# Moving the row products of a modulation from fixed places in VectorE's order to the start of the weight split

## What was changed

`COND_AT` becomes a list of job numbers: in the first two parts `ada` stands in quarter 1 of the job and `ada2` in quarter 2, in the last part one tile each stands in quarters 0 and 2. The step is taken out of the auxiliary steps and called at the start of VectorE's split of the same quarter of the next job, ahead of the wait for the high half. It waits for TensorE to leave slot q and writes its element-wise result, which nobody reads, to `wlo[:, q]` as 4-byte values in place of a byte buffer `junk`, which is removed. The step that forms the modulation's gain for layer 0 moves from job `gu0` to job `d1[0]`.

```diff
--- before.py
+++ after.py
@@ -33,9 +33,9 @@
 ON_DVE = ((0, 1, 2), (4, 5))
 RING, LEAD = 5, 2
 C2W = 60
-COND_AT = (((2, 3, 0), (3, 3, 1), (4, 3, 1), (5, 2, 0), (6, 3, 0), (7, 3, 0), (8, 2, 0), (9, 3, 1), (13, 3, 1), (14, 2, 1), (15, 2, 1), (16, 1, 1), (17, 0, 1), (19, 0, 0), (20, 2, 1), (22, 2, 1), (24, 2, 1), (26, 2, 1), (28, 1, 1), (29, 1, 1), (30, 2, 1), (34, 1, 1), (35, 0, 1), (36, 2, 0), (38, 1, 1), (39, 2, 1), (40, 2, 1), (42, 3, 0), (43, 3, 1), (44, 2, 1), (45, 3, 0), (53, 1, 0), (54, 1, 0), (55, 1, 0), (56, 2, 0), (61, 3, 0), (63, 3, 0), (64, 2, 1), (68, 3, 0), (69, 3, 0), (70, 3, 0), (72, 1, 0), (73, 3, 0), (75, 0, 1), (76, 0, 1), (78, 1, 0), (79, 1, 0), (80, 1, 0)),
-           ((85, 1, 1), (87, 1, 0), (88, 3, 1), (91, 1, 0), (92, 0, 0), (93, 0, 0), (94, 1, 1), (95, 1, 1), (96, 0, 0), (97, 0, 0), (98, 1, 1), (99, 1, 1), (100, 0, 0), (101, 0, 0), (102, 1, 1), (103, 1, 1)),
-           ((105, 0, 0), (106, 0, 0), (107, 0, 0), (108, 2, 0), (109, 1, 0), (110, 0, 0), (111, 0, 0), (112, 2, 0), (113, 1, 0), (114, 0, 0), (115, 0, 0), (116, 0, 0), (117, 0, 0), (118, 0, 0), (118, 3, 0), (119, 2, 0), (121, 0, 0), (121, 3, 0), (122, 3, 0), (123, 3, 0), (126, 1, 0), (127, 0, 0), (127, 3, 0), (128, 3, 0), (129, 3, 0), (130, 3, 0), (131, 3, 0), (133, 1, 0), (134, 1, 0), (136, 1, 0), (137, 1, 0), (138, 1, 0)))
+COND_AT = ((2, 3, 4, 5, 6, 7, 8, 9, 10, 11, 14, 15, 16, 17, 18, 21, 22, 23, 24, 25, 26, 27, 28, 29, 30, 31, 32, 33, 35, 37, 39, 40, 44, 45, 46, 48, 49, 50, 57, 58, 61, 62, 64, 65, 69, 70, 72, 73),
+           (74, 82, 83, 86, 88, 89, 91, 92, 93, 95, 96, 97, 99, 100, 101, 103),
+           (105, 106, 107, 109, 110, 111, 113, 114, 115, 117, 122, 123, 127, 128, 136, 137))
 EPS = 1e-6
 NEG = -1e30
 MAGIC = 1597463007.0
@@ -256,6 +256,7 @@
     ups += [gate_up(c) for c in range(4, 6)]
     d1 = down(1, ups[2:4], 8)
     mod(d1[0], 0, 0, "mix", "c", "x")
+    mod(d1[0], 1, 0, "mix gain", "c", "x")
     d2 = down(2, ups[4:6], 6)
 
 
@@ -444,7 +445,6 @@
     t_next = prenorm(d1[1], 2, d2[0], 2, 0, "c", 0, "RA", 0, [("ctx_in", None, 0, 16), ("cp_done", j_q0, 1, 1)])
     put(d2[1], 1, "gb", src=("g_final",))
     J, co, wo = mixer(0, "c", t_next, (0, 1, 2))
-    mod(J["gu0"], 0, 0, "mix gain", "c", "x")
 
     fin = Step("final", after={"act": [("res_done", d2[1], 1, 1)], "dve": [("res_done", d2[1], 1, 1)]})
     J["ga0"].aux[2].insert(0, fin)
@@ -494,17 +494,16 @@
     tail = [Step("po", res="x", wait=f2[-1])]
 
 
-    places = [at for part in COND_AT for at in part]
+    places = [(j, 1) for j in COND_AT[0]] + [(j, 1) for j in COND_AT[1]] + [(j, q) for j in COND_AT[2] for q in (0, 2)]
     assert places == sorted(places) and len(places) == LAYERS * 6 * KT
-    for i, (j, q, later) in enumerate(places):
+    for i, (j, q) in enumerate(places):
         l, r = i // (6 * KT), i % (6 * KT)
         p = Step("ada", l=l, r=r, v=0)
         p.lead = LEAD + 1
         jobs[j].aux[q].append(p)
         if l == 0 or r < 2 * KT:
             p.then = [Step("ada2", of=p, l=l, r=r, v=1)]
-            u = 4 * j + q + later
-            jobs[u // NQ].aux[u % NQ] += p.then
+            jobs[j].aux[q + 1] += p.then
 
     count = {}
     frees = dict(cp="cp_done", q="q_cp", kv="kv_cp", res="res_done", gelu="ge_out", glu_a="gl_a", glu_g="gl_th",
@@ -702,7 +701,6 @@
         gsc = sb("gsc", [P, 4, 16])
         st = sb("st", [P, 16, 16])
         den = sb("den", [P, 64])
-        junk = sb("junk", [P, D], mybir.dt.uint8)
         tabT = sb("tabT", [N_BUCKETS, HEADS1])
 
         gps = ctx.enter_context(nc.psum_tensor("gps", [P, 2, 2 * NW], F32))
@@ -1721,14 +1719,15 @@
                 dve.wait_ge(sem["pp_th"], 1)
                 stt(CB[:, :, :], TT[:, :, :], 1.0, CB[:, :, :], ALU.add, ALU.mult).then_inc(sem["cond_in"], 1)
 
-            def ada(p):
+            def ada(p, nxt, q):
 
                 a = p.of or p
                 if a.n == 0:
                     dve.wait_ge(sem["cond_in"], 1)
+                dve.wait_ge(used[q], nxt.i)
                 dve.wait_ge(loaded[a.at % RING], 16 * (a.at // RING + 1))
                 i = MODS[p.l, "xc"[p.v]]
-                stt(junk[:, :], raw[:, a.at % RING].rearrange("p a n -> p (a n)"), 0.5, CB[:, p.v, :],
+                stt(wlo[:, q].rearrange("p a n -> p (a n)"), raw[:, a.at % RING].rearrange("p a n -> p (a n)"), 0.5, CB[:, p.v, :],
                     ALU.mult, ALU.mult, accum_out=modc[:, i, p.r:p.r + 1]).then_inc(sem["ad_sum"], 1)
                 dve.wait_ge(sem["ad_sum"], p.sums)
 
@@ -1960,7 +1959,7 @@
                 stt(olo[:, p.slot, ks, :], tiles(RB[:, half], 4), 0.5, f32(ohi[:, p.slot, ks, :]), ALU.mult,
                     ALU.subtract).then_inc(sem["ln_lo"], 1)
 
-            stages = dict(pn_stat=pn_stat, final=final, po=po, T=T, pp_c=pp_c, ada=ada, ada2=ada, pp=pp, pp2=pp2, toep=toep, ba=ba, ynM=yn_scale, ynL=yn_lo, ma=ma,
+            stages = dict(pn_stat=pn_stat, final=final, po=po, T=T, pp_c=pp_c, pp=pp, pp2=pp2, toep=toep, ba=ba, ynM=yn_scale, ynL=yn_lo, ma=ma,
                           maV=maV, mod=mod, rope=rope, rq=rq, rk=rk, at=at, atR=atR, atL=atL, gv_rms=gv_rms, gv_norm=gv_norm, spatial=spatial,
                           conv=conv, ln_mean=ln_mean, ln_norm=ln_norm, ln_mul=ln_mul, ln_lo=ln_lo)
             LATE = ("conv", "ynM", "rq", "rk", "gv_rms", "gv_norm", "final")
@@ -2112,8 +2111,11 @@
             evacs = dict(res=res_add, gelu=gelu, branch=branch, relu2=relu2, acc=acc, accy=accy, ycp=ycp, cgate=cgate, up=up)
             second = dict(gelu=gelu_out, relu2=relu2_lo, cgate=cgate_silu, up=up_lo, glu_g=glu_g)
 
-            def split(jb, q):
-
+            def split(jb, q, host=None):
+
+                for p in host.aux[q] if host else []:
+                    if p.kind in ("ada", "ada2"):
+                        ada(p, jb, q)
                 dve.wait_ge(hi_done[q], jb.i + 1)
                 tt(part(wlo, jb, q), raw_part(jb, q), f32(part(whi, jb, q)), ALU.subtract).then_inc(lo_done[q], 1)
 
@@ -2137,7 +2139,7 @@
                         wait(dve, *jb.after.get("dve", []))
                         evacs[jb.evac](jb, psum_job(jb))
                     if nxt:
-                        split(nxt, q)
+                        split(nxt, q, jb)
                     if jb.halved:
                         if q in (0, NQ - 1):
                             half_lo(jb, int(q > 0))
```

## The program it belongs to

```python
for l in range(DEPTH_2):
    mod = (jax.nn.silu(c) @ ada_w[l] + ada_b[l])[:, None, :]
    sh1, sc1, g1, sh2, sc2, g2 = jnp.split(mod, 6, axis=-1)
    modc = jax.nn.silu(c_ctx) @ ada_w[l] + ada_b[l]
    shc1, scc1, gc1, shc2, scc2, gc2 = jnp.split(modc, 6, axis=-1)
    h = modulate(rms_norm(x, mix_pre_g[l]), sh1, sc1)
    hc = modulate(rms_norm(xc, mix_pre_g[l]), shc1, scc1)
    ...            # attention, gated MLP, convolution, merged into y
    x = x + g1 * rms_norm(y, mix_post_g[l])
    h2 = modulate(rms_norm(x, ffn_pre_g[l]), sh2, sc2)
    x = x + g2 * rms_norm(sq_relu_mlp(h2, w_ff1[l], w_ff2[l]), ffn_post_g[l])
    if not last:
        ...        # the same for the context stream xc, with shc1 ... gc2
```

## Baseline

| | |
|---|---|
| median of 3 runs | 2074.0 us (2073.14 to 2076.85) |
| the profiled execution | 2073.14 us, span 2071.3 us |
| TensorE busy | 1982.4 us (96%) |
| VectorE busy | 1679.1 us (81%) |
| ScalarE busy | 1113.7 us (54%) |
| DMA | 404.65 MB, mean 195 GB/s |

### One profiled run, no edit

One profiled execution on the slowest core, in us unless ns is written; L12 is line 12 of the kernel. 1 busy time (PEld: TensorE's weight loads), 2 busy tenths in 40 slices (PEclk: granted clock), 3 DMA queues, 4 the chain that ended last, 5 costly groups with the idle time before them and its releaser, 6 DMA issues.

```text
span 2071.3 us, 29703 instructions
## 1 busy us (share of the span) xinstructions
PE 1982.4 (96%) x11317; PEld 1692.7 (82%) x11317; DVE 1679.1 (81%) x2616; ACT 1113.7 (54%) x1529; POOL 111.5 (5%) x217
## 2 busy tenths in 40 slices
PE   7999979999989999999999999999999999998998
PEld 6877879989878778888777888888888887787886
DVE  5888678888978987988988888977888889876665
ACT  5555444455574365566436654554665664365553
POOL 3000000000004000001300000000000013000000
PEclk9999989999999999999999999999999999999999
DMA  8546466667666655655656667777666566654653
GB/s 264 191 125 205 157 205 204 193 206 250 195 140 202 205 185 191 193 153 177 206 170 192 211 218 247 238 244 239 229 221 197 154 192 204 193 176 130 210 179 121
DMA packets 196718, 404.65 MB, mean 195 GB/s; under 512 B 15815, under 2 KB 18067, under 8 KB 196576
## 3 DMA queue, kind: packets, MB, share of 16 engines
q1 hardware_dynamic: 187888, 387.50, 59.9%
q0 software_dynamic: 8688, 15.25, 2.5%
HBM read 396.74 MB, written 1.10 MB: 192 GB/s over the span
## 4 chain that ended last, share of the span: by engine, by line
PE 73%; DVE 13%; ACT 7%; issue 4%; DMA 2%; DVEq 0%; ACTq 0%
PE gps L1189 13%; PE gps L1191 13%; PE gps L1190 13%; PE gps L1213 8%; PE gps L1196 5%; PE gps L1198 5%; PE gps L1197 5%; PE gps L1215 4%; DVE wlo L2118 3%; ACT whi L1586 2%; PE aps L1125 2%; PE gps L1173 2%; DVE Yc L1934 2%; PE aps L971 1%; PE aps L1097 1%
## 5 line engine op out<-in xcount | busy, mean ns | idle before, releaser
L2118 DVE TENSOR_TENSOR wlo<-raw,whi 128x1024 fp32r<-128x1024 f32 (+1 forms) x648 | 760.2, 1185 | 248.8 <-ACT whi L1586 246.2
L1586 ACT ACTIVATE whi<-raw 128x1024 fp32r<-128x1024 f32 (+1 forms) x648 | 660.4, 1027 | 538.0 <-PE gps L1191 376.8
L1189 PE MATMUL gps<-whi,both 128*128 128x512 f32 x1624 | 649.1, 400 | 9.5 <-DVE wlo L2118 9.5
L1191 PE MATMUL gps<-whi,both 128*128 128x512 f32 x1624 | 634.2, 391 | 0.0
L1190 PE MATMUL gps<-wlo,both 128*128 128x512 f32 x1624 | 633.9, 390 | 0.0
L1189 PEld LDWEIGHTS gps<-whi,both 128*128 128x128 f32 x1624 | 305.8, 188 | 82.7 <-DVE wlo L2118 14.8
L1191 PEld LDWEIGHTS gps<-whi,both 128*128 128x128 f32 x1624 | 305.4, 188 | 65.5
L1190 PEld LDWEIGHTS gps<-wlo,both 128*128 128x128 f32 x1624 | 306.0, 188 | 60.8
L1196 PE MATMUL gps<-both,whi 128*128 128x256 f32 x960 | 276.0, 288 | 2.5 <-DVE wlo L2118 2.5
L1197 PE MATMUL gps<-both,whi 128*128 128x256 f32 x960 | 271.5, 283 | 0.0
L1198 PE MATMUL gps<-both,wlo 128*128 128x256 f32 x960 | 271.5, 283 | 0.0
(11 more groups left out here) (306 smaller groups left out, 1746.3 us busy)
## 6 DMA issues: line engine op xcount, KB each, us to landing
raw<-w_in SPq DMA_DIRECT2D x232, 512.0 KB, 4.3
raw<-w_ff SPq DMA_DIRECT2D x192, 512.0 KB, 4.6
raw<-ada_wT SPq DMA_DIRECT2D x96, 512.0 KB, 4.4
raw<-w_attn_o SPq DMA_DIRECT2D x24, 512.0 KB, 4.3
raw<-w_gmlp_o SPq DMA_DIRECT2D x24, 512.0 KB, 4.0
raw<-w_conv_o SPq DMA_DIRECT2D x24, 512.0 KB, 4.3
raw<-w_out SPq DMA_DIRECT2D x24, 512.0 KB, 4.7
raw<-w_gate SPq DMA_DIRECT2D x20, 512.0 KB, 4.6
```

The source lines that it names most:

```text
L1189: mm(om, ah, whi[:, q, i, :], start=first, stop=False)
L1191: t = mm(om, al, whi[:, q, i, :], start=False, stop=last)
L1586: A_(part(whi, jb, q), raw_part(jb, q), ACT.Copy).then_inc(hi_done[q], 1)
L2118: tt(part(wlo, jb, q), raw_part(jb, q), f32(part(whi, jb, q)), ALU.subtract).then_inc(lo_done[q], 1)
```

## Forecast, written ahead of the run

The prediction took TensorE to bound the kernel, busy 1982.4 of 2071.3 us. Its terms, 4 us for attention plus 2 us for the norm minus 1 us for filled waits, gave 5 us more: 2079 us, range 2066 to 2095 us.

## Timing with the edit

Change in run time: +1.6%.

The changed kernel takes 2108.4 us (2104.3 to 2112.3) against 2074.1 us: a ratio of 1.016, interval 1.0139 to 1.018, or 34 us slower. The profiled execution has a span of 2102.1 us, 30.8 us longer.

The account below looks back on a forecast made before the run.

Parts of the forecast that it names:

- The direction: Whole kernel: slower was given a chance of 0.48, faster 0.25, and within 0.2% 0.27.
- With four slots the delay of the low halves is hidden: Low halves of the weights, behind the moved products: four slots hide their delay, so nothing was counted.
- A low half comes at most 1.30 - 1.03 = 0.27 us later: VectorE's split, where it was idle: product starts with ScalarE's copy, delaying the low half at most 0.27 us.
- Twelve products stand in the context stream's attention: Between softmax steps, second and third quarters: twelve products replace about six; half of 7.8 us reaches TensorE, about 4 us.
- Two pairs stand ahead of the first norm on the path: Output projection, jobs 10 and 11, where none stood: one or two products late, counted as 2 us.
- Filling waits for the high half gives back 1 us: VectorE's waits for the high half, 246.2 us idle in 252 waits: filling them returns about 1 us.

## Afterwards

### Why the prediction was wrong

The forecast was 2079 us with a range of 2066 to 2095 us; the kernel takes 2108.4 us, 34.3 us more than before in place of 5. The direction held; the size was off by a factor of seven. The step that failed is the one that counted nothing for the low halves coming later. The largest single cause of the longer time is that products now stand between the low halves which TensorE needs at once, in the MLPs' halved jobs: 14.0 us.

1. **With four slots the delay of the low halves is hidden, and nothing is counted for it.** This step failed. In a halved job of the MLPs TensorE does half of the output columns over all four weight slots, then the other half. 28 of the 160 products stand in such jobs, and with those alone issued early again the kernel took 2094.4 us, 14.0 us less. The waits of before were rightly read (TensorE waited only 12.3 us for low halves, and 33.2 us after the change), but they belonged to an order in which no product stood between the low halves of two halved jobs in a row. TensorE leaves all four slots in the second half of such a job, and the next one needs all four in its first half, so by this order the slack is three eighths of 11.3 us, some 4 us (an estimate), and not three quarters as in other jobs. In one such job the first and last low half came 5.3 us apart before and 7.9 us apart after, two products of 1.30 us more; TensorE waited 0.73 and 0.80 us at the third and fourth, and the job took 13.5 us in place of 11.3.

2. **A low half comes at most 1.30 - 1.03 = 0.27 us later, since a product runs beside ScalarE's copy.** This holds only where VectorE has nothing else to do in that time. VectorE's waits for the high half fell only from 246.2 to 234.4 us; products now waited 12.8 + 3.0 us for TensorE, which they never did before, and 8.8 us in place of 3.2 for their own tile. With the old places and only the new call, with its wait for the slot, the kernel took 2102.6 us, and VectorE stood still 37.7 us for TensorE ahead of products. Of the 7.2 us that run lost in the context stream's mixer, 5.9 were TensorE's clock: with single waits of up to 3.5 us there, the same matmuls took 327.9 us in place of 322.0, at a granted clock of 0.98 in place of 1.00 (part of the time at 1.2 GHz). The prediction has no term for that.

3. **The moved gain step has no term in the sum.** It carries two stores of 4 KB, one behind the other. The first took 13.3 us to land; the core moved 348 GB/s from 438 to 442 us, around its start, and 43 GB/s from 446 to 450 us, and ScalarE waited 8.6 us for a weight tile. The last down projections (jobs 35 to 37) took 38.5 in place of 30.8 us; with the step back in its old job 29.0 us. This is not 8 us of the total by itself: in the old job, with the new places around it, the store made the attention's job 49 25.0 us long (17.5 before), and the kernel stayed at 2108.1 us. Before, the stores stood beside 7 weight loads and no tile of the modulation (27 us from 588 us); with the new places they stood beside 9 weight loads and 2 tiles (35 us from 590 us), and in the two runs without the tiles job 49 took 20.6 and 22.0 us, so the tiles are part of it and a part stays open. The Trainium skill (DMA: Bandwidth & Descriptors, Rules for kernel authors) says that a strided last dimension lowers to one descriptor per element. This store writes single 4-byte elements that lie 512 bytes apart in DRAM, and its 13.3 us for 4 KB, beside a median of 4 to 5 us for a weight load of 512 KB over the whole run, fit that, though no run here laid the store out otherwise.

4. **Twelve products stand in the context stream's attention, and half of their extra 7.8 us reaches TensorE: 4 us.** The term was too large there and missing elsewhere. The jobs of that attention took 131.7 us in place of 132.1: jobs 45, 46 and 48 became 1.2, 1.2 and 0.4 us longer, and the store had left. Taking the products out of job 46 gave 14.4 to 13.2 us; taking them out of job 45 brought no clear gain, since in the one run where that job fell by 1.4 us the job ahead of it rose by 1.5. In the main stream's attention the same mechanism cost 4.2 us in one job (20.5 in place of 16.3): two products stand ahead of the softmax's reciprocal there, TensorE waited 2.5 us and then ran part of the job at half rate (granted clock 0.92). This is read from the trace; no run moved these products alone.

5. **Two pairs stand ahead of the first norm on the path: 2 us.** The place was right, the size half: moving the tiles of jobs 10 and 11 away took jobs 9 to 13, the norm among them, from 44.8 us in the changed kernel to 40.9 us, 3.9 us less. The count was of one or two late products; two jobs with a pair each stand there. And the places were not quite empty before: one product of job 9's pair ran in job 10.

6. **Filling waits for the high half gives back 1 us.** No gain from filling waits can be told apart in the traces. Jobs 14 to 20 are 4.4 us shorter, but by a pair that went away: before, the pair of job 19 stood ahead of the second norm, after a wait of 3.2 us for its tile, and TensorE waited 12.5 us at the transposes behind that norm; after the change no product stands there and it waited 6.5 us. TensorE's clock does not explain the gain: its busy time in these jobs is 76.3 us before and 76.7 us after. In the run with the old places and the new call these jobs took 90.5 us, so the gain belongs to the new places; no run moved this pair alone.

With the halved jobs, the store and the tiles of jobs 10, 11, 33 and 45 to 50 undone together the kernel took 2089.5 us: 19 of the 34 us. By the trace of that run, what is left lies in the context stream's mixer (7.3 us, of which TensorE's busy time is 5.4 us at a granted clock of 0.98), the main stream's mixer (6.4 us) and job 33 (3.6 us); none of these was isolated.

### What to carry to other kernels

A short wait count says how much slack the old order left, not how much the new order has: find the place where the buffer's release and its next use are closest (here two halved jobs in a row) and cost the moved work there. Filler work belongs where its engine waits for nothing downstream, and giving it a wait on another engine turns an idle gap into a queue. A moved line that starts a DMA moves that DMA's contention too: read what else loads at both places. Where TensorE's waits grow, read its granted clock and its busy time beside them: part of the price here came after the wait.

### What the runs showed of the hardware that was not expected

While a 4 KB store of 4-byte elements was on its way the core moved 43 GB/s (446 to 450 us), and 41 GB/s (602 to 612 us) when the store stood at another place of the program. In a job in which TensorE waited 9.6 us its granted clock was 0.80, and the same matmuls took 15.4 us in place of 13.5 at 1.00. Writing 128x1024 results as 4 bytes in place of 1 changed nothing on VectorE (1218 and 1219 ns).
